# A decoder layer on eight cores: a four-block start of the FFN, separate buffers for h1, one Newton chain per half, outer chains on VectorE

**Profile.** The page is one execution under the profiler, slowest core; times in us unless marked ns, Lnnn a source line. Parts: engine busy times, 40 slices in busy tenths (PEclk is TensorE's granted clock), DMA queues, the critical chain, the costliest instruction groups (busy, mean ns, idle before and its releaser), DMA issues.

```text
span 2923.2 us, 46306 instructions; the slowest of 8 cores (2898.6 to 2923.2 us)
## 1 busy us (share of the span) xinstructions
PE 2728.9 (93%) x14674; PEld 1291.1 (44%) x14674; DVE 1509.4 (52%) x2704; ACT 917.5 (31%) x1920; POOL 585.0 (20%) x1921
## 2 busy tenths in 40 slices
PE   3999989999899999799999999899999999989997
PEld 2544444444444444344444444444444444444443
DVE  2364456557546554475445654375545655744433
ACT  3211234324423233342323323242323432442111
POOL 3101121221221022312121121221112122122103
PEclk9999999999999999999999999999999999999998
DMA  8767486496398455794479455695468648534742
GB/s 179 112 122 148 95 188 127 126 178 118 84 207 153 98 109 116 170 208 113 99 190 209 95 102 113 150 223 124 108 130 206 148 111 178 105 83 103 187 81 78
DMA packets 116156, 399.94 MB, mean 137 GB/s; under 512 B 13776, under 2 KB 15440, under 8 KB 115920
## 3 DMA queue, kind: packets, MB, share of 16 engines
q0 software_dynamic: 68400, 235.67, 46.2%
q1 hardware_dynamic: 47520, 161.32, 16.9%
HBM read 542.78 MB, written 56.23 MB: 205 GB/s over the span
## 4 chain that ended last, share of the span: by engine, by line
PE 78%; issue 5%; DMA 5%; DVE 4%; POOL 4%; ACT 2%; POOLq 0%; SPq 0%; DVEq 0%; ACTq 0%
PE ps L665 73%; PE ps L708 2%; DMA xst<-x 1%; DVE xn L1171 1%; PE ps L840 1%; POOL sm L1462 1%; ACT pT L1047 1%; POOL sm L1465 1%; POOL sm L1468 1%; DMA hF<-x 1%; POOL sm L1472 1%; POOL sm L1457 1%; DMA n1b<-h 1%; PE ps L852 1%; DMA wt<-w_xv 1%
## 5 line engine op out<-in xcount | busy, mean ns | idle before, releaser
L665 PE MATMUL ps<-uF,wt 128*128 128x512 bf16 x5632 | 1310.0, 385 | 33.7 <-DVE sg L1143 33.0
L665 PEld LDWEIGHTS ps<-uF,wt 128*128 128x128 bf16 x5632 | 550.4, 99 | 689.9 <-issue 77.9
L665 PE MATMUL ps<-wt,act 128*128 128x512 bf16 x2816 | 635.0, 382 | 3.3 <-DMA wt<-w_ffn_out 2.8
L969 ACT ACTIVATE sg<-ps 128x512 f32<-128x512 f32 x374 | 216.2, 579 | 1010.3 <-PE ps L665 983.3
L665 PEld LDWEIGHTS ps<-wt,act 128*128 128x128 bf16 x2816 | 274.6, 98 | 332.1 <-issue 14.4
L1143 DVE SCALAR_TENSOR_TENSOR sg<-sg,ps 128x512 f32<-128x512 f32 x374 | 246.7, 660 | 275.9 <-ACT sg L969 275.0
L1158 DVE SCALAR_TENSOR_TENSOR hF<-ps,hF 128x512 f32<-128x512 f32 x256 | 176.2, 691 | 352.9 <-PE ps L665 331.2
L1151 DVE TENSOR_TENSOR act<-sg,ps 128x512 bf16<-128x512 f32 x352 | 242.2, 688 | 150.3 <-PE ps L665 126.2
L665 PE MATMUL ps<-uM,wt 128*128 128x512 bf16 x1088 | 261.8, 384 | 18.4 <-ACT pT L1047 8.3
L665 PE MATMUL ps<-wt,mixT 128*128 128x512 bf16 x1024 | 238.3, 379 | 8.1 <-ACT pT L1047 3.9
L1489 POOL DMA_DIRECT2D wt<-w_ffn_in x176 | 96.0, 551 | 551.2 <-PE ps L665 390.1
(11 more groups left out here) (160 smaller groups left out, 2087.4 us busy)
## 6 DMA issues: line engine op xcount, KB each, us to landing
wt<-w_ffn_in POOLq DMA_DIRECT2D x176, 512.0 KB, 9.7
wt<-w_ffn_out POOLq DMA_DIRECT2D x64, 512.0 KB, 6.3
hF<-x SPq DMA_DIRECT2D x32, 512.0 KB, 19.4
wt<-w_cx POOLq DMA_DIRECT2D x32, 512.0 KB, 10.3
h<-hF SPq DMA_DIRECT2D x32, 512.0 KB, 12.1
hM<-h SPq DMA_DIRECT2D x32, 512.0 KB, 16.0
wt<-w_mo POOLq DMA_DIRECT2D x32, 512.0 KB, 6.6
wt<-xa POOLq DMA_DIRECT2D x32, 512.0 KB, 4.5
```

Of the source, the lines that this page charges most:

```text
L665: m = e.matmul(out, lhsT=a, rhs=b, start=i == 0, stop=i == len(pairs) - 1)
L969: e.activation(out=t[:, 0:n], in_=ps[:, B.of(unit), 0:n], func=AF.Tanh, scale=0.5).then_inc(*act_gate.tick(("sg", unit)))
```

**Starting point.**

| what | before |
| --- | --- |
| median of 3 runs | 2918.11 us |
| the profiled execution's own time | 2924.81 us |
| its span (slowest core) | 2923.2 us |
| TensorE busy | 2728.9 us, 93% |
| VectorE busy | 1509.4 us, 52% |
| ScalarE busy | 917.5 us, 31% |
| GpSimd busy | 585.0 us, 20% |
| TensorE idle before transposes, released by VectorE's scaling (xn) | 84.0 us, 31 times |
| TensorE idle before FFN and other matmuls, released by VectorE's gate eviction (sg) | 33.0 us, 12 times |

**Reference program.**

```python
h = x + 0.5 * swiglu(rms_norm(h, g_ffn1), w_ffn1_in, w_ffn1_out)      # f1
u = rms_norm(h, g_mix)                                                 # "N1"
proj = u @ w_mix_in                  # q, k, v, gate_b, gate_c, xc
attn = sliding_window_attention(q, k, v, sinks)    # window 128
conv = short_gated_conv(xc, gate_b, gate_c, conv_w)
h = h + concat(rms_norm(attn), rms_norm(conv)) @ w_mix_out
h = h + memory_cross_attention(rms_norm(h, g_xattn), rms_norm(mem, g_mem), ...)
h = h + 0.5 * swiglu(rms_norm(h, g_ffn2), w_ffn2_in, w_ffn2_out)      # f2
return rms_norm(h, g_final)
```

**Patch.** The first job's units begin at index 6 instead of 14: blocks 0 to 3 are normed ahead of them, blocks 4 to 7 and the halo beside the first units. The chains of the first two pairs of blocks and of the last job's final norms run on VectorE; the function `newton` is the same, with engine and semaphore as arguments. The loads of the masks leave the start of GpSimd's queue. Odd halves load h1 into four buffers of their own, which lie over pT, pf, qr and xs; where a half runs beside a whole job alone, the loads come 12 indices ahead instead of 4. The first norm of a half has one chain over four blocks instead of two over two. In the two jobs with two halves beside them, the load and chain of the next job's first pair come 10 indices earlier.

```diff
-PRE = 14
+PRE = 6
...
     for q in range(4):
+        s = (1, 2, PRE, PRE + 2)[q]
         for i in range(2):
-            put(1, "sq", ("FN", 0, q), i)
-        put(2 + q, "newton", ("FN", 0, q))
-        for i in range(2):
-            put(2 + q, "xn", ("FN", 0, q), i)
-            put(3 + q, "T", ("FN", 0, q), i)
-    put(7, "sq", ("FH",), 0)
-    put(8, "newton", ("FH",))
-    put(8, "xn", ("FH",), 0)
-    put(9, "T", ("FH",), 0)
+            put(s if q else 1, "sq", ("FN", 0, q), i)
+            put(s + 1 + q % 2, "xn", ("FN", 0, q), i)
+            put(s + 2 + q % 2, "T", ("FN", 0, q), i)
+        put(s + q % 2, "newton", ("FN", 0, q))
+    put(PRE + 5, "sq", ("FH",), 0)
+    put(PRE + 6, "newton", ("FH",))
+    put(PRE + 8, "xn", ("FH",), 0)
+    put(PRE + 9, "T", ("FH",), 0)
...
+                    ahead = 10 if twice and q == 0 else 0
                     if not (twice and q >= 2):
-                        put(f - 3 + i, "xload", ("FN", j + 1, q), i)
-                    put(f + i, "sq", ("FN", j + 1, q), i)
+                        put(f - 3 + i - ahead, "xload", ("FN", j + 1, q), i)
+                    put(f + i - ahead, "sq", ("FN", j + 1, q), i)
...
-            put0(base - 4, "n1load", H, b)
+            put0(base - (4 if scale == 1.0 else 12), "n1load", H, b)
...
-    for q in range(2):
-        for i in range(2):
-            put(q, "sq", ("N1", H, q), i)
-            put(2 + 2 * q + i, "xn", ("N1", H, q), i)
-            put(4 + 2 * q + i, "T", ("N1", H, q), i)
-        put(1 + q, "newton", ("N1", H, q))
+    for i in range(4):
+        put(i // 2, "sq", ("N1", H), i)
+        put(2 + i, "xn", ("N1", H), i)
+        put(4 + i, "T", ("N1", H), i)
+    put(1, "newton", ("N1", H))
...
-    n1buf = [at("n1a", [128, D], F32, qr_addr), at("n1b", [128, D], F32, xs_addr)]
+    n1buf = [at(f"n1{i}", [128, D], F32, a) for i, a in enumerate((pT_addr, pf_addr, qr_addr, xs_addr))]
...
+    def on_dve(nk):
+
+        return nk in (("FN", 0, 0), ("FN", 0, 1)) or nk[:2] == ("FIN", 7)
...
             for s in seen.need(("max", k), ("pfread", r_pf.prev(k)) if r_pf.prev(k) is not None else None,
+                               ("xn", ("N1", k[1]), 1)):
...
-        e.dma_start(out=cbf[:, :, :], in_=consts_d.ap()).then_inc(*s_const[0].tick(("consts_in",)))
-        e.dma_start(out=maskb[:, :, :], in_=masks_d.ap()).then_inc(*s_const[0].tick(("consts",)))
-        e.dma_start(out=maskx[:, :, :], in_=first_d.ap()).then_inc(*s_const[1].tick(("maskx",)))
+        e.dma_start(out=cbf[:, :, :], in_=consts_d.ap()).then_inc(*s_const[0].tick(("consts",)))
...
+            if k == PRE + 12:
+                e.dma_start(out=maskb[:, :, :], in_=masks_d.ap()).then_inc(*s_const[1].tick(("masks",)))
+                e.dma_start(out=maskx[:, :, :], in_=first_d.ap()).then_inc(*s_const[3].tick(("maskx",)))
...
-            while loads and loads[0][0] < k and (k >= 6 or loads[0][2] == (0, "in", 0)):
+            while loads and loads[0][0] < k:
...
-                behind = {1: ("hF", 0, 3), 2: ("hF", 0, 7)}.get(tF.of[key]["i"]) if key in tF.of else ("hF", 0, 7)
+                behind = {1: ("hF", 0, 3), 2: ("hF", 0, 5)}.get(tF.of[key]["i"]) if key in tF.of else ("hF", 0, 7)
...
         def load_n1(H, b):
-            if b < 2:
-                load_x(("N1", H, 0), b)
-                return
             r0 = HALO + H * 512 + b * 128
-            for s in seen.need(("stored", job_of("f1", H // 2), 4 + b), ("Sdone", H - 1), ("added", ("q", H - 1, 3)),
-                               ("ztaps", H - 1, 3), ("xsread", H - 1, 3)):
+            over = ([("Vdone", H - 1)], [("pfread", ("x", H - 1, 7))], [("Sdone", H - 1), ("added", ("q", H - 1, 3))],
+                    [("ztaps", H - 1, 3), ("xsread", H - 1, 3)])[b]
+            for s in seen.need(("stored", job_of("f1", H // 2), 4 + b), *over):
                 e.wait_ge(*s)
...
```

More of the change, by code:

```diff
@@ L274, in plan @@
                 for i in range(2):
+                    ahead = 10 if twice and q == 0 else 0
                     if not (twice and q >= 2):
-                        put(f - 3 + i, "xload", ("FN", j + 1, q), i)
-                    put(f + i, "sq", ("FN", j + 1, q), i)
+                        put(f - 3 + i - ahead, "xload", ("FN", j + 1, q), i)
+                    put(f + i - ahead, "sq", ("FN", j + 1, q), i)
                     put(f + 3 + i, "xn", ("FN", j + 1, q), i)
                     put(f + 5 + i, "T", ("FN", j + 1, q), i)
-                put(f + 2, "newton", ("FN", j + 1, q))
+                put(f + 2 - (10 if twice and q == 0 else 0), "newton", ("FN", j + 1, q))
         for n, H in enumerate(BESIDE.get(j, ())):
@@ L467, in build_program @@
     junk = at("junk", [128, D], BF16, sq_addr)
-    pf = [sb(f"pf{i}", [128, 2, 256], F32) for i in range(2)]
+    pf_addr = room(4096)
+    pf = [at(f"pf{i}", [128, 2, 256], F32, pf_addr + 2048 * i) for i in range(2)]
     pb = sb("pb", [128, 6, 256], BF16)
@@ L524, in build_program @@
     s_hM = [sig(f"hM_landed{i}", 16) for i in range(4)]
-    s_n1 = [sig(f"n1_landed{i}", 16) for i in range(2)]
+    s_n1 = [sig(f"n1_landed{i}", 16) for i in range(4)]
     s_h2 = [sig(f"h2_stored{i}", 16) for i in range(4)]
@@ L540, in build_program @@
     pool_root = sig("pool_newton_step")
+    dve_root = sig("dve_newton_step")
     dve_const = sig("dve_consts_ready")
@@ L547, in build_program @@
     dve_out = sig("dve_bank_evicted")
-    every = [*s_prod, *s_const, *s_tF, *s_tM, *s_xst, *s_hF, *s_hst, *s_hM, *s_n1, *s_h2, s_gF, s_gM, s_cs, s_csh, s_pos, *s_tab,
+    every = [dve_root, *s_prod, *s_const, *s_tF, *s_tM, *s_xst, *s_hF, *s_hst, *s_hM, *s_n1, *s_h2, s_gF, s_gM, s_cs, s_csh, s_pos, *s_tab,
              pe_full, pool_root, act_gate, act_norm, act_out, act_prob, act_tab, dve_const, dve_ffn, dve_norm, dve_rope,
@@ L594, in n_src @@
         if kind == "N1":
-            H, b = nk[1], 2 * nk[2] + i
+            H, b = nk[1], i
             if H % 2 == 0:
                 return hF[:, b, :], [("res", job_of("f1", H // 2), 1, n, b) for n in range(2)]
-            if b < 2:
-                return xst[r_xs.of((nk, i))][:, :], [("xl", nk, i)]
-            return n1buf[b - 2][:, :], [("n1", H, b)]
+            return n1buf[b][:, :], [("n1", H, b)]
         if kind == "NH":
@@ L607, in n_width, with newton @@
     def n_width(nk):
+        if nk[0] == "N1":
+            return 4
         return 1 if nk[0] in ("FH", "NH") or nk[:2] == ("FIN", 7) else 2
+    def on_dve(nk):
+        return nk in (("FN", 0, 0), ("FN", 0, 1)) or nk[:2] == ("FIN", 7)
+    def newton(e, seen, root, key, f, n, nfeat, after, *names):
+        for s in seen.need(*after):
+            e.wait_ge(*s)
+        ss, v, y, a = (f[:, i, 0:n] for i in range(4))
+        vi, yi = v.bitcast(I32), y.bitcast(I32)
+        e.tensor_scalar(out=v, in0=ss, scalar1=1.0 / nfeat, scalar2=RMS_EPS, op0=ALU.mult, op1=ALU.add).then_inc(
+            *root.tick(("nt", key, 0)))
+        for s in seen.need(("nt", key, 0)):
+            e.wait_ge(*s)
+        e.tensor_scalar(out=yi, in0=vi, scalar1=-0.5, scalar2=float(MAGIC), op0=ALU.mult, op1=ALU.add).then_inc(
+            *root.tick(("nt", key, 2)))
+        for it in range(3):
+            for s in seen.need(("nt", key, 2 + 4 * it)):
+                e.wait_ge(*s)
+            e.tensor_tensor(out=a, in0=y, in1=y, op=ALU.mult).then_inc(*root.tick(("nt", key, 3 + 4 * it)))
+            for s in seen.need(("nt", key, 3 + 4 * it)):
+                e.wait_ge(*s)
+            e.tensor_tensor(out=a, in0=a, in1=v, op=ALU.mult).then_inc(*root.tick(("nt", key, 4 + 4 * it)))
+            for s in seen.need(("nt", key, 4 + 4 * it)):
+                e.wait_ge(*s)
+            e.tensor_scalar(out=a, in0=a, scalar1=-0.5, scalar2=1.5, op0=ALU.mult, op1=ALU.add).then_inc(
+                *root.tick(("nt", key, 5 + 4 * it)))
+            for s in seen.need(("nt", key, 5 + 4 * it)):
+                e.wait_ge(*s)
+            e.tensor_tensor(out=y, in0=a, in1=y, op=ALU.mult).then_inc(
+                *root.tick(("nt", key, 6 + 4 * it), *(names if it == 2 else [])))
     def n_gain(nk):
@@ L634, in n_dst @@
             return memT[:, :, i * 128:(i + 1) * 128], []
-        b = 2 * nk[2] + i
+        b = i if nk[0] == "N1" else 2 * nk[2] + i
         over = ("uMfree", nk[1] - 1, "xs") if nk[0] == "N1" else ("uMfree", nk[1], "conv")
@@ L639, in from_xst @@
     def from_xst(nk, i):
-        if nk[0] == "MEM" or (nk[0] == "N1" and nk[1] % 2 and nk[2] == 0):
+        if nk[0] == "MEM":
             return True
@@ L769, in k_unit @@
             b = open_bank(key, FIXED["k"])
-            for s in seen.need(("u", ("N1", H, 1), 1)):
+            for s in seen.need(("u", ("N1", H), 3)):
                 e.wait_ge(*s)
@@ L813, in scores @@
             banks = [open_bank(("S", H, 2 * gi + half), "s") for half in range(2)]
-            for s in seen.need(("qr", H, 2 * g), ("qr", H, 2 * g + 1), ("kA", H), ("kA", H, -1), ("kB", H), ("kB", H, -1), ("consts",), ("maskx",)):
```

(37 more changed lines are left out.)

**After the run.** The edit saved 0.81% of the run time.

The changed kernel takes 2894.29 us in the median of four runs, the kernel before 2919.42 us beside it: a ratio of 0.9919 (95% interval 0.9903 to 0.9936), some 24 us less. In one run of each the cores of a die had a lower clock throughout; without these the medians are 2892.89 and 2918.11 us, and all ratios here leave such runs out. The change is faster, inside the forecast range of 2860 to 2900 us, and short of the 40 us that the sum gave.

What follows compares the result with a forecast made beforehand. TensorE, busy 93% of the span, was taken as the bound. Gains of 13 (start), 17 (odd halves), 5 (clock), 3 (end) and 2 us (job changes) summed to 40 us, so 2878 us, range 2860 to 2900.

Steps and rivals of the forecast that it cites:

- the start: Before the first FFN matmul: four blocks ahead and a VectorE chain put it near 30 us instead of 53.08; gain 13 us.
- the odd halves: TensorE's waits for FFN evictions, 12.7 and 8.3 us: four separate buffers, earlier loads and one chain remove most; gain 17 us.
- the job changes: At two job changes: the earlier load may give 2 us.
- the end: Last chain, 5.6 us on GpSimd: VectorE's chain taken as half of that; gain 3 us.
- 5 us of clock: In the odd halves, where the granted clock averages 0.92: unbroken work should return about 5 us.
- The way to slower: Single chain waits for four squares, holding FFN evictions 2.5 us longer in eight halves; start's gain lost; about 2938 us.

**Why the prediction was right, and where its sum was wrong.**

The direction and the range were right. The sum was 40 us, the ratio gives some 24 us, and the two profiled executions differ by 28.3 us in the mean of their cores (2910.4 to 2882.1 us; the first was a long one for its kernel, by about 4 us). Of the terms, the start held, the odd halves were too large by a factor of three, the job changes too small by a factor of nearly six, and the end had the wrong sign. That the sum fell into the range owes something to luck: a term that was too small made up for some of one that was too large.

- **Main cause.** Three parts gain about 10 us each, and a fourth takes back twice as much as any of them gains. The FFN (the feed-forward layers, which fill most of TensorE's time) starts when four blocks are normed, at 28.3 us instead of 53.1: with the old start put back alone the mean span rose by 10.9 us, and the kernel took 2903.2 us, ratio 0.9944 instead of 0.9919. The next job's first pair of blocks is loaded, squared and chained ten indices earlier where two halves (of 512 tokens each: norms, attention, convolution) run beside a job: with that put back alone the mean span rose by 12.0 us. The h1 loads of the odd halves come earlier: with the old lead put back alone it rose by 9.2 us. Against these stands the single Newton chain over four blocks: with two chains over two blocks put back alone the span fell by 20.7 us. These numbers do not add up to the whole; what the separate buffers bring by themselves was not run.
- **The start, forecast at 13 us: right, also in its reasons.** Start and first job became 12.4 us shorter. The first matmul was forecast near 30 us and came at 28.3. Of the 25 us by which it came earlier about half was given back, as the prediction said: TensorE stood 7.3 us before the transposes of blocks four to seven (forecast: some 7 us), and these transposes, 3.0 us (forecast: about 3 us), only moved; the halo's wait and transposes are another 1.4 us. What the prediction left out is the clock: in the 42 us from the first FFN matmul on the granted clock was 0.88, before it was 0.96.
- **The odd halves, forecast at 17 us and 5 us of clock: the step that failed.** The prediction said that separate buffers, earlier loads and one chain should together remove most of the 21.0 us for which TensorE waited in two places for its gate evictions. The waits fell by 12.0 us, to 4.5 us in each place, and the four jobs with one half each became only 6.7 us shorter. The loads did their part: with the short lead put back, these jobs took 9.5 us more. But the single chain, which the prediction counted as a gain, is a loss. It cannot start before four squares are done (5.3 us after the first begins, against 2.6 us for two), VectorE, which works in order, stands before the scaling, the eviction behind it is late, and TensorE, without a free bank, stands 4.5 us where it would stand 1.7. With two chains, and all else as changed, these jobs took 1343.9 us instead of 1359.6: 22.4 us under the kernel before, near the 22 us that the prediction had put down to the three parts together, and the waits in the two places were 17.6 us shorter than before (forecast: 17 us). The whole kernel then took 2873.5 us, ratio 0.9841.
- **The job changes, forecast at 2 us: mis-sized.** The two jobs with two halves became 11.4 us shorter. In those places two norms come together, of a half and of the next job, and the chains of both run on GpSimd. With the old place the next job's chain stood between the half's two chains, which began 10.3 us apart; with the new one they began 4.7 us apart. TensorE waited there three times for the scaling, 9.7 us with the old place of the pair and 6.7 us with the new one, and the granted clock was 0.94 with the old place and 1.00 with the new one. The prediction named only the load; the chain and the two squares out of the queues, and the clock, are what it left out. Loads, squares and chain were not moved one by one.
- **The end, forecast at 3 us: wrong sign, +2.2 us.** The last chain did fall from 5.6 to 3.8 us. But on VectorE the chain of the block before it holds up the last eviction, so it began 8.2 us after the last matmul instead of 6.6: what it saved was lost before it began. The step that failed is to price the last chain only, and not the seven before it, each of which stands between two evictions of the last blocks, about 3.6 us of every 5.9. TensorE waited 2.6 us for free banks there, against 0.7 us with the chains back on GpSimd. Yet with them back there the last store still landed 1.4 us later in that stretch than in the kernel before, so the seven chains are not shown to be the whole cause. +2.2 us is also little above what such a stretch varies by.
- **The way to slower** that the prediction named, a single chain that holds VectorE's evictions longer, was real in its first part: TensorE's wait was 4.5 us with one chain and 1.7 us with two. The forecast was 2.5 us more in each of eight halves; it was 2.8 us in halves 3, 4 and 5, and 0.3 us in half 2. The other part, that the start's gain would be lost, did not come.
- **The clock.** After the 4.5 us wait 16 matmuls took 5.96 us, after the 1.7 us wait 3.61 us; the granted clock of the stretches around halves 4 and 5 was 0.96 and 0.94 with the long wait and 1.00 with the short one. The Trainium skill, page "TensorE: Matmul & The Clock Gate", section "What's actually happening", says that a gate sets the array's clock by how busy TensorE has recently been; the trace agrees, with these two pairs of numbers. So a wait cost more than its length: in the jobs with halves 3 to 5 the idle time explains 9.0 us of a 15.2 us difference.

**What to carry to other kernels.**

Where an in-order engine both scales a norm and empties the matmuls' banks, put a chain's start behind as few inputs as will do: merging two chains over two blocks into one over four saved instructions on GpSimd, which had time to spare (busy 20% of the span), and cost 15.7 us in four jobs on TensorE, which had none (93%). Look for places where two norms meet in one queue, and move one of them ahead; that was worth 12.0 us here, as much as the much larger change of the start (10.9 us). Price a wait of TensorE with the granted clock behind it, not only by its length.

**What was not expected of the hardware.**

A chain of fourteen dependent tiny operations went at 0.26 us a step on VectorE (2879.91 to about 2883.5 us for the one before the last) and 0.34 us on GpSimd (1515.15 to about 1519.8 us), whether one, two or four columns wide on GpSimd. Beside VectorE's scalings of the last blocks the chain's second step took 1.09 us on GpSimd instead of 0.19 (at 2913.42 us in the kernel before); with that step as short as elsewhere the last chain would have taken 4.7 us and not 5.6. Why it is slow there was not tested. GpSimd's closing drain took 4.6 us in the kernel before, 9.5 us with the last chains put back on GpSimd, and 9.9 to 11.1 us on the cores of the changed kernel, where it began some 60 us before the end and was hidden. When GpSimd works to the last, that drain can end the span: with the chains put back it did, about 5 us after the last store. What sets its length stays open.
